# Halo transfers behind the rows of x, a ring of quarter buffers in the convolution's norm, swishes and value units in another order, sums in head 2

**Profile.** The page is one execution under the profiler, slowest core; times in us unless marked ns, Lnnn a source line. Parts: engine busy times, 40 slices in busy tenths (PEclk is TensorE's granted clock), DMA queues, the critical chain, the costliest instruction groups (busy, mean ns, idle before and its releaser), DMA issues.

```text
span 1235.8 us, 26575 instructions; the slowest of 8 cores (1226.4 to 1235.8 us)
## 1 busy us (share of the span) xinstructions
PE 1076.5 (87%) x8973; PEld 590.6 (48%) x9082; DVE 684.5 (55%) x1184; ACT 742.5 (60%) x1199; POOL 352.4 (29%) x455
## 2 busy tenths in 40 slices
PE   2668859983588889989998998999999999999997
PEld 2446535782354545545555444444444444444443
DVE  3996434255345454454310897888888888822222
ACT  3666444264986688898998698555555555511111
POOL 3875322211025211332310221333343333300000
PEclk9879979996699899999999999999999999999999
DMA  9933141422111111111041585232223322222232
GB/s 242 200 123 105 4 89 25 74 55 34 13 14 14 13 11 25 39 31 32 19 112 29 157 233 132 48 56 52 52 51 61 68 53 34 65 72 103 103 125 96
DMA packets 92019, 88.52 MB, mean 72 GB/s; under 512 B 66320, under 2 KB 69392, under 8 KB 91628
## 3 DMA queue, kind: packets, MB, share of 16 engines
q1 hardware_dynamic: 81168, 64.58, 18.9%
q0 software_dynamic: 10720, 22.24, 11.2%
HBM read 86.84 MB, written 16.78 MB: 84 GB/s over the span
## 4 chain that ended last, share of the span: by engine, by line
PE 67%; DVE 9%; ACT 8%; issue 8%; SPq 3%; DMA 2%; POOL 1%; DVEq 0%; ACTq 0%; POOLq 0%
PE ps L1031 24%; PE ps L1055 12%; PE ps L945 9%; PE ps L970 6%; SPq L543 3%; PE ps L797 2%; ACT nT L1242 2%; ACT R L1150 2%; PE ps L907 2%; DMA win<-win 2%; PE ps L774 2%; PE ps L776 1%; ACT PT L1212 1%; PE ps L891 1%; PE ps L885 1%
## 5 line engine op out<-in xcount | busy, mean ns | idle before, releaser
L1212 ACT ACTIVATE PT<-ps 128x1024 bf16<-128x1024 f32 x320 | 296.1, 1036 | 43.4 <-PE ps L945 41.7
L1031 PE MATMUL ps<-nT,wup 128*128 128x512 bf16 x1374 | 306.2, 380 | 4.9 <-DVE acc L1537 2.9
L1031 PEld LDWEIGHTS ps<-nT,wup 128*128 128x128 bf16 x1408 | 135.2, 97 | 166.1 <-issue 5.6
L1264 ACT ACTIVATE acc<-ps,vecs 128x512 f32<-128x512 f32 x176 | 127.2, 774 | 136.6 <-PE ps L1031 136.6
L945 PE MATMUL ps<-QT,KT 96*128 96x512 bf16 (+6 forms) x672 | 192.5, 375 | 3.7 <-ACT PT L1212 0.9
L970 PEld LDWEIGHTS ps<-Vt,PT 128*128 128x128 bf16 (+1 forms) x2496 | 112.2, 98 | 100.0 <-issue 66.3
L1535 DVE SCALAR_TENSOR_TENSOR acc<-ps,vecs,acc 128x510 f32<-128x510 f32 x176 | 131.0, 744 | 43.0 <-ACT acc L1264 43.0
L970 PE MATMUL ps<-Vt,PT 128*128 128x65 bf16 (+1 forms) x2496 | 133.5, 195 | 23.8 <-ACT PT L1212 10.8
L732 POOL TENSOR_TENSOR actT<-sg,acc 128x510 bf16<-128x510 f32 x88 | 95.8, 1088 | 197.9 <-ACT sg L1271 189.1
L1055 PE MATMUL ps<-wdn,actT 128*128 128x512 bf16 x690 | 151.4, 379 | 0.7
L1537 DVE SCALAR_TENSOR_TENSOR acc<-ps,vecs,acc 128x510 f32<-128x510 f32 x176 | 131.7, 748 | 18.3
(11 more groups left out here) (173 smaller groups left out, 1410.5 us busy)
## 6 DMA issues: line engine op xcount, KB each, us to landing
xt<-xw SPq DMA_DIRECT2D x32, 512.0 KB, 4.2
wup<-wup POOLq DMA_DIRECT2D x22, 512.0 KB, 5.1
xt<-xp SPq DMA_DIRECT2D x16, 512.0 KB, 8.4
h_spill<-h SPq DMA_DIRECT2D x64, 128.0 KB, 2.3
h1r<-h_spill SPq DMA_DIRECT2D x16, 512.0 KB, 4.1
out<-outs SPq DMA_DIRECT2D x15, 512.0 KB, 2.9
wdn<-wdn POOLq DMA_DIRECT2D x22, 256.0 KB, 5.8
swT<-R SPq DMA_DIRECT2D x256, 8.0 KB, 1.8
```

The source lines that it names most:

```text
L1031: mm = e.matmul(ps[:, b0 + z, :], wups[j % 4][:, kc, z * 128:(z + 1) * 128], nT2[:, kc, k, 0:SEG], start=(kc == 0), stop=(kc == 7))
L1212: e.activation(PTs[g % 3][:nk, 0:w], ps[:nk, b0:b0 + 2, :].rearrange("p b c -> p (b c)")[:, 0:w], AF.Exp, scale=SCALE).then_inc(s_exp, 1)
L1264: e.activation(accs[m % 3][z][:], ps[:, up_bank(m) + z, :], AF.Identity, bias=vecs[:, V_FB + cc:V_FB + cc + 1], scale=vecs[:, V_FW + cc * ...
```

**Old kernel.**

| | us |
|---|---|
| median of 3 runs | 1232.93 (1232.85 to 1235.07) |
| the profiled execution | 1237.63 |
| its span on the slowest core (core 2) | 1235.8 |
| spans of the eight cores | 1226.4 to 1235.8 |
| TensorE busy | 1076.5 (87%) |
| ScalarE busy | 742.5 (60%) |
| VectorE busy | 684.5 (55%) |
| GpSimd busy | 352.4 (29%) |

**Task.**

```
n = rms_norm(h); z = n @ w_in -> a | gate | c_q | c_kv | k_r
u = a * sigmoid(gate)
u = causal_depthwise_conv(u, conv_w, conv_b)        # 31 taps
u = silu(layer_norm(u, conv_ln_g, conv_ln_b))       # 512 channels
q = rms_norm(c_q) @ w_uq; k, v = rms_norm(c_kv) @ w_ukv; rotary parts on q and k_r
o = block_causal_attention(q, k, v)                 # 8 heads
h = h + concat(rms_norm(u), rms_norm(o)) @ w_out
h = h + ffn(rms_norm(h)); out = rms_norm(h)
```

**Patch.** Stage 1: the 64 halo transfers leave the loop over blocks and follow it; SyncE waits for their landing ahead of the key and mask rows. Stage 2: `ybf` and `ysq` become rings of six quarter buffers (`slot_free` gives the slice whose sums must be done), with halo buffers of their own; GpSimd squares the quarters 1 and 3 of each slice behind its copy; the sums of slice 2 come one unit earlier and the sums go to bank 6; `dve_norm` is split, the last scaling goes behind the last eviction, and for slice 3 the parts are spread over units of attention. TensorE starts attention after 16 evictions and waits for the 17th ahead of stats 3. Attention: the value unit 5, the key unit of the meta tokens and value unit 4 go between the first groups; ScalarE does the swish of slice 2 ahead of the first group and that of slice 3 ahead of group 5; the S units go from head 1 to head 2.

```diff
-    ybf = A.up("ybf", [128, 16, 132], BF)
-    ysq = A.up("ysq", [128, 16, 132], BF)
+    ybf = A.up("ybf", [128, 6, 4, 128], BF)
+    ysq = A.up("ysq", [128, 6, 4, 128], BF)
+    ybh = A.up("ybh", [128, 16, 4], BF)
+    ysh = A.up("ysh", [128, 16, 4], BF)
...
-    STAT_AFTER = {5: 0, 9: 1, 13: 2}
-    NORM_AFTER = {7: 0, 11: 1, 14: 2}
+    STAT_AFTER = {5: 0, 9: 1, 12: 2}
+    def on_pool(x):
+        return CU[x][1] in (1, 3)
+    def squares(x, pool):
+        return sum(on_pool(y) == pool for y in range(x + 1))
+    def slot_free(s, v):
+        return (4 * s + v - 6) // 4 + 1
...
-    U3 = slot_supply(0, 0, 0, "act") + [key_unit(0, NPRE, "act"), value_unit(0, 4)]
-    for k in range(3):
+    U3 = [key_unit(0, 0, "act"), query_unit(0, 0), key_unit(0, KOWN, "act"), value_unit(0, 0)]
+    U3 += spread(slot_units(0, 0), [key_unit(0, NPRE, "act"), value_unit(0, 5), value_unit(0, 4), key_unit(0, SEG, "act"), query_unit(0, 1)])
+    U3 += [key_unit(0, KOWN + SEG, "act"), value_unit(0, 1), value_unit(0, 6)]
+    for k in range(1, 3):
         U3 += spread(slot_units(0, k), slot_supply(0, 0, k + 1, "act"))
...
-        if h == 1:
-            mixed = [y for i, x in enumerate(mixed) for y in ([("S", i // 4 - 1, None, None, "dve"), x] if i in (4, 8, 12, 16) else [x])]
+        if h == 2:
+            mixed = [y for i, x in enumerate(mixed) for y in ([("S", i // 3 - 1, None, None, "dve"), x] if i in (3, 6, 9, 12) else [x])]
...
-            if b == 29:
-                e.wait_ge(s_glu, 4)
-                for f in range(4):
-                    for gm in range(4):
-                        for i in range(4):
-                            e.dma_start(R[f * 32:f * 32 + 32, 4 * i + gm, :, 0:8],
-                                        uTh[gm * 32:gm * 32 + 32, i, f * 32:f * 32 + 32].rearrange("c (s n) -> c s n", s=4)).then_inc(s_relh, 16)
+        e.wait_ge(s_glu, 4)
+        for f in range(4):
+            for gm in range(4):
+                for i in range(4):
+                    e.dma_start(R[f * 32:f * 32 + 32, 4 * i + gm, :, 0:8],
+                                uTh[gm * 32:gm * 32 + 32, i, f * 32:f * 32 + 32].rearrange("c (s n) -> c s n", s=4)).then_inc(s_relh, 16)
         for s in range(4):
             e.wait_ge(s_glu, 8 + 4 * s)
...
+        e.wait_ge(s_relh, 16 * 64)
...
@@ pool_program
-            if s >= 1 and x != 13:
-                e.wait_ge(s_pstat, s)
+            if v >= 0 and 4 * s + v >= 6:
+                e.wait_ge(s_pstat, slot_free(s, v))
             e.wait_ge(s_y, x + 1)
...
+                y = ys[s][:, 4 * v:4 * v + 4, 0:128]
+                e.tensor_copy(ybf[:, (4 * s + v) % 6, :, :], y).then_inc(s_ybf, 1)
+                if on_pool(x):
+                    e.tensor_tensor(ysq[:, (4 * s + v) % 6, :, :], y, y, ALU.mult).then_inc(s_ysp, 1)
...
@@ pe_stats
+        for (c0, full, halo) in ((0, ybf, ybh), (256, ysq, ysh)):
+            for g in range(16):
+                mm = e.matmul(ps[:, 6, c0:c0 + 128], phase_mean, full[:, (4 * s + g // 4) % 6, g % 4, :], start=(c0 == 0 and g == 0), stop=(g == 15), skip_group_check=True)
+            if s == 3:
+                for g in range(16):
+                    mm = e.matmul(ps[:, 6, c0 + 128:c0 + 132], phase_mean, halo[:, g, :], start=False, stop=(g == 15), skip_group_check=True)
...
@@ pe_attention
-        e.wait_ge(s_y, 17)
+        e.wait_ge(s_y, 16)
...
                 if gidx[u] == 0:
+                    e.wait_ge(s_y, 17)
                     pe_stats(e, 3)
-                if r % 3 == 2 and r < 6:
-                    e.wait_ge(s_m2a, 4)
-                    e.wait_ge(s_var, 8)
...
                 if g == 0:
                     e.wait_ge(s_mem3, 2)
+                    e.wait_ge(s_m2a, 4)
+                    e.wait_ge(s_var, 8)
...
@@ act_stage2
-        for x in range(6):
-            act_square_unit(e, x)
+        act_square_unit(e, 0)
+        act_square_unit(e, 2)
+        act_square_unit(e, 4)
         act_moments(e, 0)
         act_square_unit(e, 6)
         act_root(e, 0)
-        act_square_unit(e, 7)
         act_swish(e, 0)
         act_square_unit(e, 8)
-        act_square_unit(e, 9)
         act_moments(e, 1)
         act_square_unit(e, 10)
         act_root(e, 1)
-        act_square_unit(e, 11)
         act_swish(e, 1)
         act_square_unit(e, 12)
+        act_moments(e, 2)
         act_square_unit(e, 13)
-        act_moments(e, 2)
-        act_square_unit(e, 14)
         act_root(e, 2)
         act_square_unit(e, 15)
-        act_square_unit(e, 16)
...
@@ act_attention
             if u in gidx and gidx[u] == 0:
+                act_swish(e, 2)
                 act_moments(e, 3)
                 act_root(e, 3)
-            if u in gidx and gidx[u] == 4:
-                act_swish(e, 2)
+            if u in gidx and gidx[u] == 5:
                 act_swish(e, 3)
...
@@ dve_stage2
-            if x in STAT_AFTER:
-                dve_variance(e, STAT_AFTER[x])
-            if x in NORM_AFTER:
-                dve_norm(e, NORM_AFTER[x])
+            if x in (6, 10, 13):
+                dve_variance(e, (x - 5) // 4 if x < 13 else 2)
+            if x in (7, 11, 14):
+                dve_centre(e, (x - 7) // 4 if x < 14 else 2)
+            if x in (7, 11):
+                dve_scale(e, (x - 7) // 4, 0)
+                dve_scale(e, (x - 7) // 4, 1)
+        dve_scale(e, 2, 0)
+        dve_scale(e, 2, 1)
...
@@ dve_attention
             if t == first_group + 1:
                 dve_variance(e, 3)
-                dve_norm(e, 3)
+            if t == first_group + 3:
+                dve_centre(e, 3)
+            if t in (first_group + 4, first_group + 5):
+                dve_scale(e, 3, t - first_group - 4)
+            if t == first_group + 6:
+                dve_halo_gain(e)
```

More of the change, by code:

```diff
@@ L812, in pe_stats @@
     def pe_stats(e, s):
-        w = 132 if s == 3 else 128
-        e.wait_ge(s_ybf, last_conv_unit(s) + 1)
-        e.wait_ge(s_ysq, last_conv_unit(s) + 1)
+        x = last_conv_unit(s)
+        e.wait_ge(s_ybf, x + 1)
+        e.wait_ge(s_ysq, squares(x, False))
+        e.wait_ge(s_ysp, squares(x, True))
         if s >= 1:
@@ L1123, in act_square_unit @@
         s, v = CU[x]
-        if s >= 1 and x != 13:
-            e.wait_ge(s_pstat, s)
+        if v >= 0 and 4 * s + v >= 6:
+            e.wait_ge(s_pstat, slot_free(s, v))
         e.wait_ge(s_y, x + 1)
         if v < 0:
-            e.activation(ysq[:, :, 128:132], ys[s][:, :, 128:132], AF.Square).then_inc(s_ysq, 1)
+            e.activation(ysh[:], ys[s][:, :, 128:132], AF.Square).then_inc(s_ysq, 1)
         else:
-            e.activation(ysq[:, 4 * v:4 * v + 4, 0:128], ys[s][:, 4 * v:4 * v + 4, 0:128], AF.Square).then_inc(s_ysq, 1)
+            e.activation(ysq[:, (4 * s + v) % 6, :, :], ys[s][:, 4 * v:4 * v + 4, 0:128], AF.Square).then_inc(s_ysq, 1)
     def act_root(e, s):
@@ L1142, in act_moments @@
             e.wait_ge(s_rs, s)
-        e.activation(cstat[:, 0, 0:w], ps[:, 5, 0:w], AF.Copy).then_inc(s_mean, 1)
-        e.activation(cstat[:, 1, 0:w], ps[:, 5, 0:w], AF.Square).then_inc(s_m2a, 1)
+        e.activation(cstat[:, 0, 0:w], ps[:, 6, 0:w], AF.Copy).then_inc(s_mean, 1)
+        e.activation(cstat[:, 1, 0:w], ps[:, 6, 0:w], AF.Square).then_inc(s_m2a, 1)
     def act_swish(e, s):
@@ L1385, in dve_norm, with dve_scale, dve_halo_gain @@
             y = ys[s][:, 8 * hf:8 * hf + 8, 0:w]
+            if hf == 0:
+                e.wait_ge(s_ysq, squares(last_conv_unit(s), False))
+                e.wait_ge(s_ysp, squares(last_conv_unit(s), True))
+                e.wait_ge(s_ybf, last_conv_unit(s) + 1)
             e.tensor_tensor(y, y, cstat[:, 0, 0:w].unsqueeze(1).broadcast_to([128, 8, w]), ALU.subtract).then_inc(s_t1, 1)
-        e.wait_ge(s_rs, s + 1)
-        e.wait_ge(s_t1, 2 * s + 2)
-        for hf in range(2):
-            y = ys[s][:, 8 * hf:8 * hf + 8, 0:w]
-            e.tensor_tensor(y, y, cstat[:, 2, 0:w].unsqueeze(1).broadcast_to([128, 8, w]), ALU.mult).then_inc(s_t2, 1)
-        if s == 3:
-            yh = ys[s][:, :, 128:132]
-            e.wait_ge(s_t2, 8)
-            e.tensor_tensor(yh, yh, vecs[:, V_LG:V_LG + 16].unsqueeze(2).broadcast_to([128, 16, 4]), ALU.mult).then_inc(s_hz, 1)
-            e.wait_ge(s_hz, 1)
-            e.tensor_tensor(yh, yh, vecs[:, V_LB:V_LB + 16].unsqueeze(2).broadcast_to([128, 16, 4]), ALU.add).then_inc(s_hz, 1)
+    def dve_scale(e, s, hf):
+        w = 132 if s == 3 else 128
+        if hf == 0:
+            e.wait_ge(s_rs, s + 1)
+            e.wait_ge(s_t1, 2 * s + 2)
+        y = ys[s][:, 8 * hf:8 * hf + 8, 0:w]
+        e.tensor_tensor(y, y, cstat[:, 2, 0:w].unsqueeze(1).broadcast_to([128, 8, w]), ALU.mult).then_inc(s_t2, 1)
+    def dve_halo_gain(e):
+        yh = ys[3][:, :, 128:132]
+        e.wait_ge(s_t2, 8)
+        e.tensor_tensor(yh, yh, vecs[:, V_LG:V_LG + 16].unsqueeze(2).broadcast_to([128, 16, 4]), ALU.mult).then_inc(s_hz, 1)
+        e.wait_ge(s_hz, 1)
```

(1 more changed line is left out.)

8 lines of the change are left out of this document (4 added, 4 removed).

**Forecast.** TensorE, busy 87%, was taken as the bound, with gains only where it idles or runs at the lower clock. Terms -19.2 - 6.5 - 1.5 = -27.2 us from the median 1232.93 gave 1206, range 1197 to 1216.

**After the run.** Change in run time: -1.6%.

The changed kernel takes 1213.15 us (median; 1212.55 to 1214.44). Its ratio to the kernel before is 0.9839, 95% interval 0.9819 to 0.9858: 17 to 22 us faster, about 20. Executions in which a die ran at a lower granted clock, and took longer, are left out of all times and ratios here. The profiled execution took 1212.55, with a span of 1210.8 on core 0; core 2, the slowest before, now takes 1207.8 where it took 1235.8.

The account below looks back on a forecast made before the run.

Parts of the forecast that it names:

- Part 1: Stage 1: with halo transfers behind x, TensorE's hole and slow clock go, the convolution starts at 211.2; -19.2 us.
- What is pushed back: SyncE's queue: delayed halos, placements, mask and key rows stay hidden, tightest by 2 to 4 us; uncovered, 0 to 5 us.
- Part 2: Convolution's norm: period between reciprocals falls from 17.33 to 15.4 us, first key product 53.9 after convolution start; gain 7.2 us.
- GpSimd's squares at 0: Norm: eight squares of 1.09 us on GpSimd cost 0; up to 3.3 us if they hold up VectorE.
- Part 3: Start of attention: group 0 at 16.1, group 5 at 38.7 us against 38.1 before; returns -0.6 of the norm's 7.2.
- rival (a): Attention's new order returns nothing: bank 7 waits at the lower clock eat the norm's whole gain; 1213 us, chance 0.13.
- Part 4: Sums moved from head 1 to head 2: head 1 loses 2.2 to 6, head 2 gains 2.2 to 4.5; -1.5 us.
- The sum: Whole kernel: -19.2 - 6.5 - 1.5 = -27.2 us, giving 1206 from the median of the runs.
- the minus 4.7: The profiled execution, 1237.63 us, was 4.7 above the runs' median, 1232.93; the sum was taken from the median.
- (b): Heads 1 and 2 answer more: full 6 us in head 1 and its lower clock's 4 us gone; 1198, chance 0.10.
- (d): Slower: SyncE's queue takes longer per transfer, at 1.4 us the convolution starts 25 us later; 1250, chance 0.05.
- (e): Stage 1's stall stays, since x waits for its buffers after all; 1225 us, chance 0.02.

Follow-up runs that it names:

- e11: The kernel of e10 with 16 of the 64 halo transfers cut in two, so 80 stand ahead of the placements; ratio 0.9859, median 1216.07 us.
- e8: The changed kernel with all 17 squares on ScalarE and none on GpSimd; ratio 0.9829.
- e10: The changed kernel with each of the eight 17-row mask transfers sent as 16 rows and 1 row; ratio 0.9805, median 1210.36 us.
- e2: The changed kernel with the halo transfers back inside the loop over blocks; ratio 0.9951.
- e7: The changed kernel with the four S units (sums) back in head 1; ratio 0.9846.
- e9: The changed kernel run again, unedited, on the chip of e10; ratio 0.9831, median 1212.85 us.

**Why the prediction was right or wrong, by its steps.**

The time came out 7 us above the 1206: above the forecast's 1201 to 1211, and inside the stated range to 1216. Parts 1, 2 and 4 went by the forecast mechanisms, with sizes off; part 3 met a wait that the sum lacked. Step by step:

- **Part 1, -19.2.** The rows arrive as worked out: issued until 141.4, no wait for x, clock 1.00. The convolution starts at 209.3 on core 2 (211.2 was forecast; -20.9) but on the median core at 210.7, only 17.3 earlier. The size was read from core 2, which before the change started the convolution 2.2 us after the median core.
- **What is pushed back.** Hidden, as forecast: no wait for a placement on any core. The cover was put at 2 to 4 us. e11 puts it at 6 to 10: on core 2 the first sixteen are issued by 195.64 + 16 x 0.73 = 207.3, and TensorE's wait ends 6.5 us later, between the landings of 2.6 and 9.2 that were taken.
- **Part 2, -7.2.** First reciprocal after 19.6 us (19.0), periods 15.7 and 15.2 (15.4), first key product 54.5 after the convolution's start (53.9), against 61.0 before: 6.5 gained where 7.2 was forecast.
- **GpSimd's squares at 0.** Right: 1.04 each (1.09 was taken), and e8 shows no price. The rule of the Trainium skill that the prediction weighed ("SBUF — State Buffer", Who interferes with whom) is seen where the two engines meet: two casts take 2.17 where 1.21 is their usual time, a square 2.01 in place of 1.04, two scales 2.85 in place of 2.36. The square ends 0.9 us after the last scale (269.79 and 268.88), about its own length: the trace agrees that the one stood still while the other ran. It costs VectorE 0.5 us and not 3.3, as the squares mostly fall elsewhere, and e8 has the 2.85 too: there the casts are enough.
- **Part 3, -0.6 of that.** The working holds where the table is out of the way: in e10 group 0 comes 16.2 us after the first key product (16.1) and group 5 39.3 (38.7). In e2, without a wait too, it is 0.7 more to group 5 than before, and 0.6 was forecast. In the changed kernel these are 17.9 and 41.0. **Here the prediction missed a wait**: the rotary table was on the list of SyncE's queue, but the step "what is pushed back" stopped at the mask and key rows, and never set the table's landing against a first query that comes 24 us earlier. On core 6 the wait took all of part 2: first key product -22.7, group 5 -15.9. On that core this is rival (a)'s outcome, and the whole kernel has nearly its time (1213), by another cause and so by chance: not bank 7, as e10 has the same units in bank 7 and comes out as worked out.
- **Part 4, -1.5.** Measured -0.5 (-1.0 by e7). Head 1 gave 3.3, within 2.2 to 6; head 2 took 2.8, within 2.2 to 4.5; the middle was taken too well. At the same clock it is -1.0 (e7); the rest went to a clock under 1.00 in head 1. GpSimd's wait for the staged rows in head 3 grew, on core 0 to 20.0 us and not to 11, and VectorE waits nowhere for it: hidden, as said.
- **The sum.** On the median core -17.3, -4.3 (parts 2 and 3, to group 5) and -0.5 make -22.1, and that is what it moved (1229.9 to 1207.8), since head 0 behind group 5 lost 0.7 and what follows head 2 won 0.7. Core 2 alone moved by 28.0. The -27.2 fits the core from which its terms were read, in part by luck, as there they came out at -20.9, -4.9 and -2.8; and with the minus 4.7 the sum was set against the median of the runs. That is **the other step that failed**: core 2 ended 5.9 us after the median core (2.2 us after it at the start of the convolution, 5.8 when head 1 was done), and none of this stands after the change, on which core 0 is last. Of the 7 us between 1206 and 1213, part 1's term makes 1.9, the table in part 3 with what is left of part 2 makes 2.2, part 4 makes 1.0. The other 2 lie between the 22.1 of the two profiles and the 20 of the times. Over the executions of e9 and of the kernel before beside it the median core goes from 1228.5 to 1208.5, 20 again: the two profiled executions happened to lie 1.4 above and 0.7 below these. What sets such differences between executions is open.
- **The other rivals.** (b) 1198: the clock of 0.90 in head 1, and the 4 us lost by it, were core 2's (59.4 us there, 55.1 on the four cores with 1.00). There was no low clock on the other cores to win back: before it was 0.94 to 1.00 on them, with the change it is 0.94 to 0.97 on all. On core 2 it rose from 0.89 to 0.94. (d): halos and placements took 0.70 and 0.72 us each; its mechanism is real, as e11 shows, and was 6 to 10 us of queue away. (e): excluded by the rows of x.

**What to carry to other kernels.**

Read a term from the median of the cores, or set a sum that was read on a late core against that core's own time alone. When a chain is shortened, list every transfer whose first reader moves forward and set each landing, not its issue, against the new need; here a table with 6 us to spare became the wait. And look at the small transfers ahead of it on the queue: their number of rows can matter more than their bytes or their issue time.

**What the runs showed of the hardware that was not expected.**

Transfers of 17 rows hold up what is queued behind them. From 250 to 260 us in the changed kernel, when the last mask transfer was out and the table not yet, the DMA share is 0.07 at 28 GB/s (third line of the stretches above); 0.07 of 16 engines is about one engine. After the split (e10, core 4, the same columns) next to nothing is left to move there:

```profile
250.00:260.00 10.00, 8.83 (x148) 8.65 (x145) 3.52 (x7) 9.19 (x22) 0.85 (x3) 0.95 0.01 2
```

On that core the table lands 4.8 us after its issue and not 16.1 as in e9, 11 us sooner on the clock of the span. The two kernels move the same bytes.

The Trainium skill bears on this: "DMA: Bandwidth & Descriptors", section "Why a DMA increments its semaphore by 16 and not by 1", says that a transfer is spread over the largest number up to 16 that divides the slowest dimension of both sides. By that 17 rows use one engine and 16 rows all of them; the 0.07 and the split agree with it.
